# Two mixture-of-experts layers on eight cores: five weight loads issued before the row tables, and another order of handing out empty visits

**Profile.** The page is one execution under the profiler, slowest core; times in us unless marked ns, Lnnn a source line. Parts: engine busy times, 40 slices in busy tenths (PEclk is TensorE's granted clock), DMA queues, the critical chain, the costliest instruction groups (busy, mean ns, idle before and its releaser), DMA issues. The chain is left out here.

```text
span 2424.9 us, 36631 instructions; the slowest of 8 cores (2361.4 to 2424.9 us)
## 1 busy us (share of the span) xinstructions
PE 1661.9 (69%) x11104; PEld 932.3 (38%) x11104; DVE 865.8 (36%) x1536; ACT 826.8 (34%) x1357; POOL 669.6 (28%) x627
## 2 busy tenths in 40 slices
PE   2666889898961678868533655798888617999900
PEld 2332555555531334434212544454444313555400
DVE  1102444444347122212112777323233271333258
ACT  2312444444310222212113333365546302333333
POOL 2021100111100434323136453021111105554277
PEclk9766998999965799988776887697778658999955
DMA  9888577777760699999978441799997105879788
GB/s 178 150 147 139 101 144 142 137 136 125 124 140 23 127 198 207 203 202 206 211 204 235 152 150 62 152 146 124 153 142 152 66 19 186 278 244 313 308 274 298
DMA packets 118017, 405.97 MB, mean 167 GB/s; under 512 B 34762, under 2 KB 36554, under 8 KB 107728
## 3 DMA queue, kind: packets, MB, share of 16 engines
q0 software_dynamic: 73200, 252.47, 56.1%
q1 hardware_dynamic: 44640, 151.16, 17.9%
HBM read 785.66 MB, written 145.29 MB: 384 GB/s over the span
## 5 line engine op out<-in xcount | busy, mean ns | idle before, releaser
L1129 PE MATMUL ps<-pc_wall,pcv_hTv 128*128 x1568 | 401.0, 403 | 91.8 <-DMA pc_wall<-wgu,pc_lidx 90.0
L1129 PEld LDWEIGHTS ps<-pc_wall,pcv_hTv 128*128 128x128 bf16 x1568 | 156.6, 102 | 278.1 <-issue 152.4
L1067 POOL DMA_INDIRECT pc_ring<-h2d,pc_gid x98 | 98.3, 1004 | 394.8 <-PE ps L1138 300.7
L1129 PE MATMUL ps<-pc_wall,pcv_AT 128*128 x784 | 189.4, 385 | 25.4 <-DVE pcv_AT L1244 20.7
L1847 ACT ACTIVATE pe_PT<-ps 128x512 bf16<-128x512 f32 x312 | 163.5, 604 | 117.9 <-PE ps L1741 117.1
L1205 ACT ACTIVATE pcv_hTv<-ps 128x1024 bf16<-128x1024 bf16 x98 | 100.3, 1023 | 285.4 <-PE ps L1138 284.2
L389 POOL DMA_DIRECT2D pb_wa<-ada_w x40 | 22.7, 567 | 518.3 <-PE ps L436 355.2
L1211 ACT ACTIVATE pcv_sg<-ps 128x512 bf16<-128x512 f32 x98 | 58.5, 597 | 308.5 <-PE ps L1129 245.7
L519 PE MATMUL ps<-pb_wout,pb_prodT 128*128 128x512 bf16 x576 | 143.3, 412 | 13.9 <-DVE pb_tmp L700 13.9
L485 PE MATMUL ps<-pb_hTg,pb_win 128*128 128x256 bf16 x1152 | 138.5, 284 | 18.4 <-DMA pb_win<-a_w_in 12.3
L488 PE MATMUL ps<-pb_win,pb_hTg 128*128 128x512 bf16 x576 | 138.7, 405 | 9.5 <-DMA pb_win<-a_w_in 9.5
(11 more groups left out here) (258 smaller groups left out, 2712.1 us busy)
## 6 DMA issues: line engine op xcount, KB each, us to landing
yd<-pcu_ysb SPq DMA_DIRECT2D x66, 512.0 KB
pb_wa<-ada_w POOLq DMA_DIRECT2D x40, 512.0 KB, 8.0
wgu_bf<-wgu POOLq DMA_DIRECT2D x9, 2048.0 KB, 100.7
yd<-pcv_ysb SPq DMA_DIRECT2D x32, 512.0 KB
wgu_bf<-wgu POOLq DMA_DIRECT2D x16, 896.0 KB, 14.8
xd<-pb_xr SPq DMA_DIRECT2D x18, 512.0 KB, 8.7
pd_xb<-xd SPq DMA_DIRECT2D x18, 512.0 KB
wdn_bf<-wdn POOLq DMA_DIRECT2D x9, 1024.0 KB, 113.0
```

The costliest lines, as they stand in the source:

```text
L1067: E.rows_in[v % RING].landed(e.indirect_dma_start(out=ring[:, v % RING, :], out_offset=None, in_=C.h2d, in_offset=bass.IndirectOffsetOnAxi ...
L1129: return e.add_instruction(mybir.InstMatmult(name=nc.get_next_instruction_name(), engine=mybir.EngineType.PE, ins=[rhs, e.lower_ap(lhsT, f ...
```

**Timings so far.**

| | before |
|---|---|
| time, median of 3 runs | 2437.89 us (2431.53 to 2511.96) |
| the profiled execution: its time | 2426.44 us |
| its span on the slowest core (core 3) | 2424.9 us |
| spans of the 8 cores | 2361.4 to 2424.9 us |
| busy: PE / DVE / ACT / POOL | 69% / 36% / 34% / 28% |
| software DMA queue (weights, rows) | 252.47 MB, 56.1% of 16 engines |
| PE idle before L1129, ended by a load of weights of layer 0 | 90.0 us, 17 times |

**Computes.**

```python
# per layer i of 2: x (8, 2048, 1024), ctx (8, 256, 1024)
x = x + g1 * mixer_i(modulate(rmsnorm(x)))     # layer 0: chunked gMLP; layer 1: window attention
h2 = modulate(rmsnorm(x), sh2, sc2)            # layer 0 also for the 256 context rows
out = x + g2 * moe(h2, ...)
# moe: 16 experts in 4 groups, 2 experts a token from its best group
for e in range(16):
    y = (silu(h @ w_gate[e]) * (h @ w_up[e])) @ w_down[e]    # 1024 -> 512 -> 1024
    out = out + gates[..., e:e+1] * y
```

**Change tried.** The weight loads of visits 0 to 4 (ten indirect loads) are issued after the event "loads" and ahead of the wait for "tables"; the gathers of rows of visits 0 and 1 come behind them. The one-hot tables `rr` and `vv`, which lay in slot 4, are moved to memory behind the ring, since slot 4 can now be written while they are in use. The seven steps in `route` that hand out empty visits are done twice: first for experts with at most two visits, then, with what remains, for those with at most three (then including those that have just grown to three).

```diff
--- before.py
+++ after.py
@@ -782,6 +782,7 @@
 RING = 6
 YB = 3
 LEAD = RING - 4
+AT_ONCE = 5
 EW = 12288
 GU = 8192
 EARLY_CAST = 7
@@ -884,13 +885,14 @@
     step(e.tensor_tensor(out=Q.cnt[:], in0=tot.unsqueeze(2).to_broadcast([128, NE, 18]),
                          in1=thr.unsqueeze(1).to_broadcast([128, NE, 18]), op=ALU.is_gt), "cnt")
     step(e.tensor_reduce(out=Q.vis[:], in_=Q.cnt[:], axis=AX.X, op=ALU.add), "vis")
-    step(e.tensor_reduce(out=Q.total[:], in_=Q.vis[:], axis=AX.X, op=ALU.add), "total")
-    step(e.scalar_tensor_tensor(out=Q.roomy[:], in0=Q.vis[:], scalar=RUN - 0.5, in1=later, op0=ALU.is_lt, op1=ALU.mult), "roomy")
-    step(e.tensor_tensor(out=Q.cnt[:, :, 0:16], in0=tri, in1=Q.roomy[:].unsqueeze(1).to_broadcast([128, NE, NE]), op=ALU.mult), "roomy_tri")
-    step(e.tensor_reduce(out=Q.base[:], in_=Q.cnt[:, :, 0:16], axis=AX.X, op=ALU.add), "roomy_before")
-    step(e.tensor_scalar(out=Q.base[:], in0=Q.base[:], scalar1=Q.total[:, 0:1], scalar2=nv - 0.5, op0=ALU.add, op1=ALU.is_lt), "spare")
-    step(e.tensor_tensor(out=Q.roomy[:], in0=Q.roomy[:], in1=Q.base[:], op=ALU.mult), "more")
-    step(e.tensor_tensor(out=Q.vis[:], in0=Q.vis[:], in1=Q.roomy[:], op=ALU.add), "filled")
+    for most in (RUN - 2, RUN - 1):
+        step(e.tensor_reduce(out=Q.total[:], in_=Q.vis[:], axis=AX.X, op=ALU.add), ("total", most))
+        step(e.scalar_tensor_tensor(out=Q.roomy[:], in0=Q.vis[:], scalar=most + 0.5, in1=later, op0=ALU.is_lt, op1=ALU.mult), ("roomy", most))
+        step(e.tensor_tensor(out=Q.cnt[:, :, 0:16], in0=tri, in1=Q.roomy[:].unsqueeze(1).to_broadcast([128, NE, NE]), op=ALU.mult), ("roomy_tri", most))
+        step(e.tensor_reduce(out=Q.base[:], in_=Q.cnt[:, :, 0:16], axis=AX.X, op=ALU.add), ("roomy_before", most))
+        step(e.tensor_scalar(out=Q.base[:], in0=Q.base[:], scalar1=Q.total[:, 0:1], scalar2=nv - 0.5, op0=ALU.add, op1=ALU.is_lt), ("spare", most))
+        step(e.tensor_tensor(out=Q.roomy[:], in0=Q.roomy[:], in1=Q.base[:], op=ALU.mult), ("more", most))
+        step(e.tensor_tensor(out=Q.vis[:], in0=Q.vis[:], in1=Q.roomy[:], op=ALU.add), ("filled", most))
     step(e.tensor_tensor(out=Q.cnt[:, :, 0:16], in0=tri, in1=Q.vis[:].unsqueeze(1).to_broadcast([128, NE, NE]), op=ALU.mult), "tri")
     step(e.tensor_reduce(out=Q.base[:], in_=Q.cnt[:, :, 0:16], axis=AX.X, op=ALU.add), "base")
     e.tensor_tensor(out=Q.vis[:], in0=Q.vis[:], in1=Q.base[:], op=ALU.add)
@@ -1033,7 +1035,7 @@
     Q.vm = W.t("vm", [128, NT0, 51], BF16)
     Q.ve = W.t("ve", [128, 51, NE], F32)
     Q.ev, Q.bst, Q.qv, Q.run, Q.slot, Q.tk = (W.t(name, [128, 51], F32) for name in ("ev", "bst", "qv", "run", "slot", "tk"))
-    P = slot_region(4, "pcm")
+    P = Region(nc, R.cur, SM_OFF, "pcm%d" % layer)
     Q.rr = [P.t("rr%d" % i, [128, NT0, 128], BF16) for i in range(2)]
     Q.vv = [P.t("vv%d" % i, [128, T, 2, nv], BF16) for i in range(2)]
     wgu, wdn = (C.wgu, C.wdn) if layer == 1 else (I.wgu[0], I.wdn[0])
@@ -1079,6 +1081,9 @@
             if layer == 1:
                 e.wait_ge(E.w_cast.sem, E.w_cast.at(NE * 128))
             e.wait_ge(E.routed.sem, E.routed.at((layer, "loads")))
+            for v in range(AT_ONCE):
+                load(v, E.w_gu, wgu, 0, GU)
+                down_weights(v)
             e.wait_ge(E.routed.sem, E.routed.at((layer, "tables")))
             for v in range(LEAD):
                 row_load(v)
@@ -1087,8 +1092,9 @@
                     e.wait_ge(E.up_mm.sem, E.up_mm.at((layer, v - S + RUN - 1)))
                 if v + LEAD < nv:
                     row_load(v + LEAD)
-                load(v, E.w_gu, wgu, 0, GU)
-                if v >= 1:
+                if v >= AT_ONCE:
+                    load(v, E.w_gu, wgu, 0, GU)
+                if v > AT_ONCE:
                     down_weights(v - 1)
             down_weights(nv - 1)
 
```

**Outcome.** Run time went down by 0.61%.

| | before | after |
|---|---|---|
| time, median of 20 runs each | 2430.95 us | 2423.72 us |
| ratio after to before | | 0.9939, 95% interval 0.9915 to 0.9964 |
| span of the profiled execution, slowest core (core 3 in both) | 2424.9 us | 2410.7 us |
| spans of the 8 cores | 2361.4 to 2424.9 us | 2367.4 to 2410.7 us |

What follows compares the result with a forecast made beforehand. The prediction took layer 0 as bound by transfers and layer 1 by PE. Its terms, 15 + 8 + 3 - 5 = 21 us, led from 2437.9 to about 2417 us, with a range from 2396 to 2440 us.

Steps and rivals of the forecast that it cites:

- Layer 0, early loads: Start of layer 0: expert 1's weights, 3.1 MB taking 17 us, fill the DMA gap; about 15 us reach the end.
- Order of empty visits in layer 0: Handing out empty visits in layer 0: PE time goes to short experts, where transfers are waited for; 3 us gained.
- Start of layer 1: First visits of PE-bound layer 1: early loads remove a stop of 8.92 us, of which 8 are gained.
- Order of empty visits in layer 1: Handing out empty visits in layer 1, taken as PE-bound: the new order gains nothing.
- Cost of the second pass of handing out empty visits: Routing of each layer, ahead of loads and tables: the second round costs 2.5 us a layer, 5 us in all.
- The way to the slower side: Row gathers queue behind weights; where two experts start among five visits, rows land some 16 us later, ending near 2450 us.

**Why the time fell by 15 us, and where the forecast of 21 us went wrong.**

The kernel became 0.6% faster (ratio 0.9939, about 15 us) because of layer 1, which is bound by PE and became 13.4 us shorter in the mean of the cores, 317.9 to 304.5 us. With the change in layer 1 alone the kernel took 0.9922 of the time before (0.9885 to 0.9958). In layer 0 the mean stayed: 448.1 us before, 449.8 and 448.1 us in two traces after. Core 3, the slowest in both traces, had 14.9 us from layer 1; another 8.5 us came from layer 0, and 9.3 us were lost outside the two layers' visits. The forecast of 2417 us had the right direction and a fair total, but three of its four terms were wrong, and that they made up for each other is luck. It also started from 2437.9 us, a median of 3 runs that 20 runs put at 2430.95.

- **Layer 0, early loads, forecast 15 us: wrong step.** The step was that the layer ends with its transfers, so that what they start earlier reaches the end. The DMA engines did start 20 us earlier, and in the first 60 us they were busy for 30.8 us in place of 29.6: they only stood still later. Two causes. The gathers of rows are issued behind the weights of expert 1 in the same queue, and PE's wait for its first rows grew from 6.2 to 19.5 us on core 3. And the weights of expert 2 belong to visit 6 or 7, counted from 0, and that load must wait until PE has done the gate and up products of visit 2 or 3 (a load waits for the visit four before it, and not three as the account of the kernel before has it). So PE's late start held the second load back: on core 3 the first load left 1.1 us behind the weight indices in place of 23.1, but that of visit 6 at 56.3 in place of 57.9. With the five down loads moved behind the gathers, PE began 13 us earlier on core 3, visit 6's load left at 43.6 us, the engines were busy for 35.2 us of the first 60 in the mean, and layer 0 took 439.4 us, 8.7 us less than the whole change on the same chip. What the early loads of the change itself bring layer 0 is 5.9 us in the mean with the old order of empty visits (453.7 to 447.8 us, same chip), 3.2 us on core 3 (474.0 to 470.8). By the Trainium skill, "DMA: Bandwidth & Descriptors", section "Queues, rings and completion order", each pair of queue row and DMA engine is a ring of its own, and an engine goes round between the rows that have work for it. The trace agrees with that: both kinds of transfer run in queue 0, and a gather issued at 793.54 us reached PE at 810.92 us, when the weights before it were through.
- **Order of empty visits in layer 0, forecast 3 us gained: wrong sign in the mean, too small on core 3.** With the early loads in place, the new order made layer 0 longer by 4.9 us in the mean (443.2 to 448.1 us, same chip), which ate what the early loads had brought. Cores 0 and 4 make 4.6 of the 4.9 us: they took 433.5 and 427.2 us with the old order and 457.2 and 440.3 with the new. By the inputs, the new order moves the start of expert 2 on these two cores from visit 5 to visit 6. Visit 5's load waits only for PE's first transposes and left at 36.6 and 34.4 us; visit 6's left at 53.3 and 52.1 us, and the DMA engines were busy for 34 and 31 us of the first 60 in place of 43 and 45. The other cores go either way (core 1 16.0 us longer, core 3 8.1 us shorter), and why was not isolated. Core 3 does gain by the order: 463.1 to 455.0 us with the early loads in place.
- **Start of layer 1, forecast 8 us: mis-sized.** The stop of 8.92 us that was read on core 3 exists only on the cores of one die. Before, the first visit of layer 1 was out at 44.5 to 48.8 us on cores 0 to 3 and at 35.5 to 36.8 us on cores 4 to 7. After the change it is out at 35.9 to 39.6 us on all. The mean gain is 3.8 us: 9.5 us on cores 0 to 3, and a loss of 1.8 us on cores 4 to 7.
- **Order of empty visits in layer 1, forecast nothing: the term that was missed.** The forecast took a full PE and a DMA share of 0.78 in the middle of the layer for the whole layer. Near its end experts have two visits, 12 us of PE's work at the 5.85 us that a visit takes, and their loads don't come that fast: in the mean the DMA share was 0.98 to 1.00 from 200 to 280 us behind the indices, with PE at 18.1 to 19.8 of 20 us. Core 4 waited 10.0 us for weights there in five stops, the mean of the cores was 6.1 us, and after the change no core waited for weights in layer 1 at all. Around these stops the granted clock of core 4 was 0.91 to 0.92, and 1.00 after the change. Behind its first visit layer 1 became 9.6 us shorter, the rest of the 13.4; the part of it beyond the waits was not split up.
- **Cost of the second pass of handing out empty visits, 2.5 us a layer: right**, 2.5 us measured in layer 0 and 2.9 in layer 1.
- **The two halves need each other in layer 1.** Early loads alone shorten layer 1 by 1.7 us, since the layer's end is set by late loads; the order alone by 7.4 us; both by 13.4 us. The whole kernel shows less of it. With the early loads alone it took 0.9966 (0.9946 to 0.9986) of the time before, with the order alone 1.0009, with both 0.9954 (0.9928 to 0.9979) on the same chip, and in the mean of the cores' spans early loads alone and both are 9.9 and 8.3 us shorter than before: with the order in both layers, layer 0 and the second passes take back what layer 1 gains by it. With the order in layer 1 only and the early loads in both, the mean span fell by 17.5 us.
- **The way to the slower side** was real as a mechanism, late rows behind weights. The weights of one expert were enough for it: by the inputs, on no core do two experts start among the first five visits. In the mean the first visit of layer 0 was out 4.6 us later, and the earlier weights made that good: at the fourth visit the changed kernel was 2.7 us ahead (67.9 to 65.2 us).

For core 3, which set the span in both traces, the sum closes: 2.1 us later indices of layer 0, -8.5 in layer 0, +6.1 between the layers (2.9 of them the second pass), -14.9 in layer 1, +1.1 behind it, together -14.1 of 2410.7 - 2424.9 = -14.2 us. About 3 us of growth between the layers are not explained. Core 3 alone closes like this: the mean of the 8 spans in these two traces fell by 2.4 us only (2393.7 to 2391.4), by 8.3 us over the executions timed on another chip. The timed ratios cannot rank the kernels at 0.992 to 0.997: their intervals overlap.

**What to carry to other kernels.**

Before moving loads ahead of something, look at what stands behind them in the same queue and at what releases the next load: a start that is 20 us earlier is worth nothing if the queue then waits for an engine that it has itself held up. Read the busy shares at the end of a stage as well as in its middle, where a stage can change what bounds it, and read a stop on every core before pricing it. In a kernel on several cores the slowest core's own data decide; a mean over cores and the time can move apart.

**What the runs showed of the hardware.**

**A stop of three engines at once, on one die.** In layer 1 of the kernel before, on core 3, ACT and DVE came to life together after 15.01 and 10.96 us, put down to "remote", and PE right behind them at 2028.93 us; cores 4 to 7, the other die, had nothing like it. Core 3:

```profile
2012.60 0.60 ACT L1211 ACTIVATE pcv_sg<-ps 128x512 bf16<-128x512 f32 x1
...
2023.73 0.99 POOL L1059 DMA_INDIRECT pc_wall<-wdn_bf,pc_lidx  x1 [0.27 <-issue]
2028.20 0.60 ACT L1211 ACTIVATE pcv_sg<-ps 128x512 bf16<-128x512 f32 x1 [15.01 <-remote]
2028.27 0.42 DVE L1244 COPY pcv_AT<-ps 128x512 bf16<-128x512 bf16 x1 [10.96 <-remote]
```

and core 4, the same two instructions:

```profile
1954.36 0.60 ACT L1211 ACTIVATE pcv_sg<-ps 128x512 bf16<-128x512 f32 x1 [2.11 <-PE ps L1129]
1954.59 0.42 DVE L1244 COPY pcv_AT<-ps 128x512 bf16<-128x512 bf16 x1 [1.19 <-PE ps L1165]
```

The stop on core 3 ends 3.5 us after the last issue of GpSimd's burst of loads. With the order alone, on another chip, cores 4 to 7 had it (first visit at 44.6 to 48.9 us) and cores 0 to 3 not. Layer 0 shows the same in all three traces in which it has no early loads: the first visit is out at 46 to 52 us on one die and at 37 to 39 us on the other. With early loads in layer 1 the first visit is out by 43 us at the latest on every core. Which part of the early loads removes the stop, and what holds the engines, was not tried.

**DVE holds up GpSimd's issues.** An indirect load takes GpSimd 0.99 us to issue; two of layer 1's early ones on core 3 of the changed kernel took longer:

```profile
1989.77 2.08 POOL L1061 DMA_INDIRECT pc_wall<-wgu_bf,pc_lidx  x1 [0.27 <-issue]
1992.12 0.99 POOL L1061 DMA_INDIRECT pc_wall<-wdn_bf,pc_lidx  x1 [0.27 <-issue]
1993.38 3.10 POOL L1061 DMA_INDIRECT pc_wall<-wgu_bf,pc_lidx  x1 [0.27 <-issue]
```

and lie over DVE's two long bf16 instructions:

```profile
1988.69 2.29 DVE L947 TENSOR_TENSOR pcm_rr<-pcr_cbf,pcr_rf 128x2048 bf16<-128x2048 bf16 x1
...
1993.33 2.29 DVE L947 TENSOR_TENSOR pcm_rr<-pcr_cbf,pcr_rf 128x2048 bf16<-128x2048 bf16 x1
```

The Trainium skill, "SBUF — State Buffer", section "SBUF: two separate sides", has DVE and GpSimd share a port pair that one of them holds for a whole instruction, a DVE instruction with two inputs in SBUF among them, and says that GpSimd can't write descriptors while it is locked out. These rows agree. Here it cost about 3 us of issue time, in the shadow of the tables: the first gather of rows went out 17.1 us behind the indices, as before.
